# An encoder layer on eight cores: large tiles as 4 KB pieces, and new orders of work behind the first weight blocks

## What was changed

Raw and split weights, `wo_p`, `urows` and `vrows` become separate tiles of 4 KB a partition, and nearly every tile has a new address. From the 15th weight block on, the list of each engine and of the load queue stands in another order. Waits for `summed` (how many groups are summed) that stood inside the loads are replaced by a few `gate(n)` entries in the list; three waits of the gathers are gone, and a few waits are added.

```diff
-        wraw = sb("wraw", [P, RAW, D])
+        wraw = [sb(f"wraw{i}", [P, D]) for i in range(RAW)]
...
+        wo_p = [sb(f"wo_p{k}", [P, D]) for k in range(KD)]
+        urows, vrows = [sb(f"urows{i}", [P, D]) for i in range(UR)], [sb(f"vrows{i}", [P, D]) for i in range(VR)]
...
             def bias_table(n):
-                    sp.wait_ge(summed, min(group_of("k", 0, 1), group_of("v", 0, 1)))
                     sp.dma_start(bias_of(n), bias_s[i]).then_inc(bias_in[n - NP], 16)
+            def gate(n):
+                sp.wait_ge(summed, n)
+                sp.sem_inc(gated_sp, 1)
             def prompt_load(to, src, sem_):
-                sp.wait_ge(summed, NB)
             def sample_load(to, src, sem_):
-                sp.wait_ge(summed, NG)
             def prompt_out(k):
-                sp.wait_ge(summed, NB)
             def streamed(b):
-                if b < STREAM:
-                    sp.wait_ge(summed, NB)
-                elif b < SRING:
-                    sp.wait_ge(t_done, t_last([("po", half) for half in range(2)]))
-                else:
+                if b >= SRING:
                     sp.wait_ge(*stream_free(b - SRING))
             def sample_out(k):
-                sp.wait_ge(summed, NG)
...
             def up_rows(p):
-                elif p == 0:
-                    pool.wait_ge(t_done, T_AT[("qp", 2)] + 1)
             def down_rows(p):
-                pool.wait_ge(t_done, t_last([("st", 2, i) for i in range(4)]))
             def both_rows(n, j):
-                elif p >= RING // 2:
-                    pool.wait_ge(t_done, t_last([("ps", STAGES - 1, half) for half in range(2)]))
             def clear_rest():
-                pool.wait_ge(summed, NB)
+                pool.wait_ge(summed, 20)
...
             def h_square(kind):
+                if kind == "p":
+                    act.wait_ge(t_done, T_AT[("cum", 2)] + 1)
...
                 if s_ == 0:
+                    dve.wait_ge(w_lo, SPLIT_AT[38] + 1)
                     dve.tensor_copy(acc_p[:, cols], t_bank(name)).then_inc(x_taken, 1)
```

More of the change, by code:

```diff
@@ L213 @@
[L213 to L217, removed]
@@ L228 @@
[L228 to L232, removed]
@@ new lines @@
+    "total": 223744, "inv": 164384, "mixS": 129504, "mixP": 172928, "part_p": 225248, "stream0": 16512,
+    "stream1": 50752, "wo0": 149376, "wo1": 142816, "wo2": 20608, "wo3": 109024, "wo4": 225248, "wo5": 65088,
+    "wo6": 173536, "wo7": 164416, "ffn_p": 185856, "ffn_s": 213696, "wrow": 125408, "xo_p": 218336, "xo_s": 36992,
+    "hf_p": 169440, "hf_s": 138592, "hT_s": 225248, "hT_p": 225248, "junk": 41088, "junk_p": 71232, "wq0": 87424,
[5 rows of a table added]
+    "qyP": 227296, "sc_s": 133632, "rest": 185856, "sv": 224640, "si": 202176, "sif": 136320, "cand": 97920,
@@ L272, in encoder_layer @@
         h_own, rstd = sb("h_own", [P, KD, OWN_W]), sb("rstd", [P, COLS])
-        wraw = sb("wraw", [P, RAW, D])
-        w = [sb(f"w_{part}", [P, WR, D], F32R) for part in ("hi", "lo")]
-        w_first = [sb(f"first_{part}", [P, WR, D], F32R) for part in ("hi", "lo")]
+        wraw = [sb(f"wraw{i}", [P, D]) for i in range(RAW)]
+        w = [[sb(f"w_{part}{i}", [P, D], F32R) for i in range(WR)] for part in ("hi", "lo")]
+        w_first = [[sb(f"first_{part}{i}", [P, D], F32R) for i in range(WR)] for part in ("hi", "lo")]
         xp = [None, sb("xp1", [P, 2, NEAR + 2 * HALO]), sb("xp2", [P, 2, 2 * PART + 2 * HALO])]
@@ L304, in encoder_layer @@
         mixS, mixP, part_p = sb("mixS", [P, KD, P]), sb("mixP", [P, KD, CH_P]), sb("part_p", [P, D])
-        wo_p, stream, wo, wrow = sb("wo_p", [P, KD, D]), [sb(f"stream{i}", [P, STREAM, D]) for i in range(SRING // STREAM)], [sb(f"wo{k}", [P, D]) for k in range(KD)], sb("wrow", [P, D])
+        wo_p = [sb(f"wo_p{k}", [P, D]) for k in range(KD)]
+        stream, wo, wrow = [sb(f"stream{i}", [P, STREAM, D]) for i in range(SRING // STREAM)], [sb(f"wo{k}", [P, D]) for k in range(KD)], sb("wrow", [P, D])
         wrow_ffn = {kind: sb(f"ffn_{kind}", [P, D]) for kind in KINDS}
@@ L485, in load, with last_weight, store_p, store_s @@
                 sp.dma_start(to, src).then_inc(sem_, 16)
+            def gate(n):
+                sp.wait_ge(summed, n)
+                sp.sem_inc(gated_sp, 1)
+            def last_weight():
+                sp.wait_ge(p_scored, 3)
+                load(wrow[:], rows_bcast(norm_final, D), last_in)
+            def store_p():
+                sp.wait_ge(normed, 1)
+                load(out[CH_S:CH_S + CH_P, :], xo["p"][0:CH_P], stored)
+            def store_s():
+                sp.wait_ge(normed, 2)
+                load(out[0:CH_S, :], xo["s"][:], stored)
             def prompt_load(to, src, sem_):
-                sp.wait_ge(summed, NB)
                 load(to, src, sem_)
             def load_keys():
-                sp.wait_ge(t_done, t_last([("po", half) for half in range(2)]))
                 load(keys_T[:], keysT, keys_in)
             def sample_load(to, src, sem_):
-                sp.wait_ge(summed, NG)
                 load(to, src, sem_)
             def prompt_out(k):
-                sp.wait_ge(summed, NB)
-                sp.dma_start(wo_p[:, k], w_out[k]).then_inc(wo_p_in[k // HALF_K], 16)
+                sp.dma_start(wo_p[k][:], w_out[k]).then_inc(wo_p_in[k // HALF_K], 16)
             def streamed(b):
-                if b < STREAM:
-                    sp.wait_ge(summed, NB)
-                elif b < SRING:
-                    sp.wait_ge(t_done, t_last([("po", half) for half in range(2)]))
-                else:
+                if b >= SRING:
                     sp.wait_ge(*stream_free(b - SRING))
@@ L559, in _ @@
             w_use(14)
+            gate(14)
             w_use(15)
+            x_piece(2, 3)
             w_use(16)
+            x_piece(2, 1)
             x_piece(2, 0)
             w_use(17)
-            x_piece(2, 1)
             x_piece(2, 2)
             w_use(18)
-            x_piece(2, 3)
             w_use(19)
@@ L571, in _ @@
             w_use(22)
+            prompt_load(wrow_ffn["p"][:], rows_bcast(norm_ffn, D), ffn_in["p"])
             w_use(23)
             w_use(24)
+            prompt_out(4)
+            prompt_out(0)
+            streamed(7)
+            gate(17)
+            prompt_out(1)
             w_use(25)
             w_use(26)
+            streamed(6)
+            prompt_out(5)
             w_use(27)
-            streamed(1)
-            prompt_out(0)
-            prompt_out(4)
+            gate(20)
@@ L580, in _ @@
+            gate(23)
+            w_use(28)
+            prompt_out(6)
             prompt_load(xo["p"][:], x_own[:, 1], own_in["p"])
             streamed(0)
-            streamed(2)
-            streamed(3)
-            w_use(28)
-            prompt_load(wrow_ffn["p"][:], rows_bcast(norm_ffn, D), ffn_in["p"])
-            prompt_out(1)
-            prompt_out(5)
-            w_use(29)
-            prompt_out(2)
-            prompt_out(6)
-            prompt_out(3)
-            prompt_out(7)
+            prompt_out(7)
@@ L593, in _ @@
+            streamed(1)
+            gate(25)
+            prompt_out(2)
+            streamed(3)
+            gate(29)
+            w_use(29)
+            prompt_out(3)
+            streamed(2)
             w_use(30)
-            streamed(6)
+            bias_table(4)
+            gate(30)
+            streamed(5)
+            streamed(4)
             load_keys()
-            streamed(7)
-            streamed(4)
-            streamed(5)
+            streamed(15)
+            gate(31)
             streamed(11)
+            streamed(14)
@@ L600, in _ @@
+            streamed(12)
+            streamed(13)
+            streamed(8)
             streamed(9)
-            streamed(8)
+            streamed(10)
             w_use(31)
-            streamed(10)
-            streamed(13)
-            streamed(12)
-            streamed(14)
-            streamed(15)
+            gate(33)
+            bias_table(9)
             w_use(32)
             w_use(33)
+            sample_out(2)
+            gate(35)
             w_use(34)
+            w_use(35)
+            bias_table(2)
@@ L631, in _ @@
-            sample_out(3)
-            sample_load(xo["s"][:], x_own[:, 0], own_in["s"])
-            sample_load(wrow_ffn["s"][:], rows_bcast(norm_ffn, D), ffn_in["s"])
-            sample_query(0)
+            sample_out(3)
+            gate(38)
+            sample_load(wrow_ffn["s"][:], rows_bcast(norm_ffn, D), ffn_in["s"])
+            sample_out(6)
+            bias_table(6)
+            w_use(37)
+            w_use(36)
+            gate(40)
+            bias_table(5)
+            w_use(38)
@@ L635, in _ @@
+            gate(42)
+            bias_table(7)
+            sample_out(5)
+            w_use(39)
+            gate(44)
+            gate(45)
+            sample_out(4)
+            gate(47)
+            sample_out(7)
+            sample_out(0)
+            bias_table(8)
+            sample_query(0)
```

(409 more changed lines are left out.)

222 lines of the change are left out of this document (86 added, 136 removed), and 44 rows, old and new, of tables (AT, T_TABLE).

## What the kernel has to compute

```python
def trunk(x, ...):
    hm = rms_norm(x, norm_mix_w)
    x = x + parallel_mixer(hm, w_in, rpb, conv_w, conv_b, dt_bias, a_log, d_skip, ssd_norm_w, w_out)
    hf = rms_norm(x, norm_ffn_w)
    x = x + peer_ffn(hf, w_query, sub_keys, expert_u, expert_v)
    return rms_norm(x, norm_final_w)

def parallel_mixer(h, w_in, ...):
    q, k, v, z, xbc, dt_raw = jnp.split(h @ w_in, splits, axis=-1)
    att = neighbourhood_attention(q, k, v, rpb)       # 8 heads, window 8 x 16 on a grid
    ssd = ssd_bidirectional(xbc, z, dt_raw, ...)      # convolution, two scans, gate, norm
    return jnp.concatenate([att, ssd], axis=-1) @ w_out

def retrieve(xb):                                     # peer_ffn, for a block of tokens
    s = einsum('thzk,hznk->thzn', xb @ w_query, sub_keys)
    # top 16 keys of each half, top 16 of their pairs: 16 experts a head and token
    gate = jax.nn.softmax(top_s, axis=-1)
    u, v = expert_u[idx], expert_v[idx]               # 16,384 experts of 1,024
    act = gelu(einsum('td,thkd->thk', xb, u), approximate=False) * gate
    return einsum('thk,thkd->td', act, v)
```

## The kernel as it stood

| | |
|---|---|
| times | 849.01 us median of 3 (843.91 to 898.3) |
| profiled execution | 835.59 us, span of its slowest core 833.8 us |
| spans of the cores | 813.9 to 833.8 us |
| PE, DVE, ACT, POOL busy | 658.2, 500.8, 296.3, 275.4 us |
| DMA | 228.82 MB, mean 274 GB/s |
| chain that ended last | PE 42%, DMA 23%, issue 13%, DVE 9%, ACT 7%, POOL 3% |

### Profiler output for the unedited kernel

How to read it: one execution, slowest core, us unless ns; L and a number is a source line. 1 busy time by engine, 2 the same in 40 slices (tenths; PEclk the granted TensorE clock), 3 DMA queues, 4 the chain that set the end, 5 groups by cost and what they waited for, 6 DMA issues and landing times.

```text
span 833.8 us, 9388 instructions; the slowest of 8 cores (813.9 to 833.8 us)
## 1 busy us (share of the span) xinstructions
PE 658.2 (79%) x2870; PEld 429.4 (51%) x2870; DVE 500.8 (60%) x1460; ACT 296.3 (36%) x696; POOL 275.4 (33%) x230
## 2 busy tenths in 40 slices
PE   5898999988989888988158758767697677767585
PEld 5797989855679866744033424324243333423232
DVE  4589783455999785724158456583655647466343
ACT  6566764146323333442021313323223222313223
POOL 3035230000334256223214443434353343443440
PEclk9899999999989999999567998989989897998888
DMA  8353723859748779799997999999999999999993
GB/s 240 121 164 126 220 77 114 278 199 308 240 154 253 263 221 320 232 292 347 349 331 250 342 306 358 321 332 335 333 341 337 338 339 344 338 333 340 330 355 156
DMA packets 48161, 228.82 MB, mean 274 GB/s; under 512 B 6352, under 2 KB 9680, under 8 KB 31600
## 3 DMA queue, kind: packets, MB, share of 16 engines
q0 software_dynamic: 27648, 167.78, 59.4%
q1 hardware_dynamic: 20464, 60.45, 22.9%
HBM read 227.56 MB, written 0.66 MB: 274 GB/s over the span
## 4 chain that ended last, share of the span: by engine, by line
PE 42%; DMA 23%; issue 13%; DVE 9%; ACT 7%; POOL 3%; SPq 2%; another core or an unknown queue 0%; DVEq 0%; POOLq 0%; ACTq 0%
PE tr L1292 16%; PE acc L849 12%; DMA rows<-in_experts,idx 12%; DMA wraw<-in_w_in 4%; DMA xo_s<-in_x_own 3%; POOL rows L718 2%; PE acc L1271 2%; DVE junk L2471 2%; DMA vrows<-in_experts,idx_p 2%; DMA wo_p<-in_w_out 2%; ACT a L1827 2%; PE acc L854 1%; ACT diag L1833 1%; DMA stream<-in_w_query 1%; DVE cjunk L2371 1%
## 5 line engine op out<-in xcount | busy, mean ns | idle before, releaser
L1292 PE MATMUL tr<-rows,diag 128*128 128x512 f32 x512 | 265.7, 679 | 102.6 <-ACT diag L1833 100.7
L2471 DVE SCALAR_TENSOR_TENSOR junk<-rows,hf_s 128x1024 f32<-128x1024 f32 x128 | 155.3, 1225 | 150.8 <-DMA rows<-in_experts,idx 150.2
L718 POOL DMA_INDIRECT rows<-in_experts,idx x128 | 160.5, 1254 | 255.3 <-PE tr L1292 179.9
L1292 PEld LDWEIGHTS tr<-rows,diag 128*128 128x128 f32 x512 | 108.9, 218 | 248.0 <-issue 133.4
L849 PE MATMUL acc<-h_hi,w_hi 128*128 128x462 f32 (+1 forms) x272 | 107.0, 393 | 15.2 <-DVE h_lo L2115 8.3
L849 PE MATMUL acc<-h_lo,w_hi 128*128 128x462 f32 (+1 forms) x272 | 102.3, 376 | 0.0
L849 PE MATMUL acc<-h_hi,w_lo 128*128 128x462 f32 (+1 forms) x256 | 95.9, 374 | 0.0
L696 POOL DMA_INDIRECT urows<-in_experts,idx_p x32 | 39.2, 1226 | 112.7 <-DVE idx_p L2378 63.1
L849 PEld LDWEIGHTS acc<-h_hi,w_hi 128*128 128x128 f32 x272 | 53.6, 197 | 26.1 <-DVE h_lo L2115 8.3
L849 PEld LDWEIGHTS acc<-h_lo,w_hi 128*128 128x128 f32 x272 | 53.7, 198 | 3.8
L706 POOL DMA_INDIRECT vrows<-in_experts,idx_p x32 | 34.1, 1066 | 63.1 <-PE tr L1230 26.0
(11 more groups left out here) (333 smaller groups left out, 883.6 us busy)
## 6 DMA issues: line engine op xcount, KB each, us to landing
wraw<-in_w_in SPq DMA_DIRECT2D x40, 512.0 KB
stream<-in_w_query SPq DMA_DIRECT2D x16, 512.0 KB, 9.6
wq<-in_w_query SPq DMA_DIRECT2D x16, 512.0 KB, 28.1
wo_p<-in_w_out SPq DMA_DIRECT2D x8, 512.0 KB, 14.7
wo<-in_w_out SPq DMA_DIRECT2D x8, 512.0 KB, 4.9
xraw<-in_xT SPq DMA_DIRECT2D x8, 462.0 KB, 6.8
bias<-in_bias_s SPq DMA_DIRECT2D x8, 288.0 KB, 6.1
rows<-in_experts,idx POOLq DMA_INDIRECT x128, 9.2
```

The source lines that it names most:

```text
L718: pool.indirect_dma_start(out=rows[p % RING][:], out_offset=None, in_=experts, in_offset=bass.IndirectOffsetOnAxis(ap=idx[:, n, j:j + 1], ...
L1292: mm = pe.matmul(st_y[:, h * 512:(h + 1) * 512], diag[:, p % RING], rows[p % RING][:, D + h * 512:D + (h + 1) * 512], start=(p == 0), stop ...
L2471: own.add(dve.scalar_tensor_tensor(junk[:, p % 2], rows[p % RING][:, 0:D], 1.0, hf["s"][:], ALU.mult, ALU.mult, accum_out=dots[:, n, j:j + ...
```

## Expected

The prediction took a TensorE-busy front with transfer waits, then a DMA-full gather stretch of fixed length, roughly 430 us, as the bounds. Savings of 12, 7, 12 and 12 us, taken at 60% as 27 us, gave 849 to 822 us, range 798 to 846.

## On the chip

Run time went down by 1.3%.

| | before | changed |
|---|---|---|
| median of the timed runs | 846.75 us (4) | 831.36 us (4) |
| ratio, 95% interval | | 0.9868 [0.9829, 0.9907] |
| profiled execution, its slowest core | 835.59 us, 833.8 us | 829.68 us, 827.6 us |
| mean span of the eight cores | 825.9 us | 819.9 us |
| chain that ended last | PE 42%, DMA 23%, issue 13% | PE 37%, DMA 32%, issue 10% |

What follows compares the result with a forecast made beforehand.

Steps and rivals of the forecast that it cites:

- the earlier start that was to bring it: Front before the sample gathers: shorter transfer waits let the gathers begin sooner, saving 27 us.
- two regimes, the second with full DMA engines: Whole kernel: a front with TensorE busy, then 128 gathers from about 399 to 812 us, DMA 99% busy at 340 GB/s.
- it keeps its length and only shifts: Sample gather stretch: it moves the same bytes after the change, so it stays roughly 430 us and only its start moves.
- 60% of 43 us of waits as an earlier start: Front: four waits shortened by 12, 7, 12 and 12 us, 43 us together, of which 60%, given as 27 us, arrives.
- the removed wait of gather buffers 4 to 7 adds nothing: Start of the sample gathers: four gathers start earlier, but the DMA engines were full there, so no gain.
- weight blocks held back by finer gates: Front, counter-case: weight block wait grows from 12.7 to over 30 us, kernel about 868 us; slower by over 2%: 0.08.
- sum durations of a chain of waits: Front: savings on the chain's waits for output weights, query weights, down rows and residual were added to 43 us.

## Afterwards

### Why the prediction was right in direction and wrong in size

The main cause of the measured outcome: behind the first sample gather the DMA engines are full, and that stretch lasts as long as its bytes take; the change took 3.8 MB out of it, from 140.6 to 136.8 MB (mean of eight cores), by moving the prompt's row gathers and some loads ahead of it. The stretch shrank from 436.5 to 425.8 us. Its start came 4.7 us later, so the mean span fell by 6.0 us. The timed runs, which go by the slowest core, gained 1.3%, some 11 us; over 17 and 4 executions the mean span fell by 7.7 us and the slowest core stood 10.0 us above the mean instead of 13.2, which no run explains.

| kernel (means of eight cores) | first gather | moved from there on | from there to the end | moved by 400 us | span |
|---|---|---|---|---|---|
| before | 389.4 us | 140.6 MB | 436.5 us | 91.7 MB | 825.9 us |
| changed | 394.1 us | 136.8 MB | 425.8 us | 93.7 MB | 819.9 us |
| changed, five output weights and a norm row late again | 411.8 us | 136.6 MB | 424.5 us | 88.5 MB | 836.2 us |
| changed, prompt's gathers in the old order | 402.9 us | 136.8 MB | 422.9 us | 91.0 MB | 825.7 us |
| changed, 4.2 MB of extra loads in the stretch | 395.7 us | 140.8 MB | 435.7 us | 93.3 MB | 831.4 us |

In every row the bytes of the stretch over its length are 321 to 324 GB/s. So the end has two terms, the start of the gathers and the bytes behind it. Bytes moved by a fixed moment, such as 400 us, hold both: 2.0 MB more by then are 6.2 us at 322 GB/s, the 6.0 us measured.

Two parts of the change are needed, each shown by undoing it alone: with five sample output weights and a norm row issued late again the kernel was 1.6% slower than the changed one and no faster than before (ratio to before 1.0024 [0.9983, 1.0065]); with the old order of the prompt's gathers it was 1.1% slower (0.9975 [0.9934, 1.0016]). The table says how: both lost it by a later start and not by bytes behind the first gather. The two overlap, since together they make more than the gain. Both kept the separate tiles and the new addresses and were no faster than before, so these bring no gain by themselves with such orders; how the other new orders count was not tried.

The direction was right partly by luck: the earlier start that was to bring it did not come, and the stretch that was said to keep its length brought it.

Point by point:

- **Held: two regimes, the second with full DMA engines.** The forecast said that the end hangs on a stretch in which the DMA engines are busy for 99% of the time. On the slowest core they moved 340 GB/s between 600 and 700 us before and 334 after, and 4.2 MB of extra loads issued into the stretch, which no computation waits for, cost 8.9 us (4.5 to 13.2 by the intervals). The Trainium skill, "DMA: Bandwidth & Descriptors", section Specifications, gives some 358 GB/s as one core's share of the memory; these two windows stay 5 and 7% below it. Its section "Issuing engines are not separate DMA queues" says that transfers of all issuing engines run on the same 16 engines and interleave; the runs agree, as the extra loads were SyncE's and the work they delayed was GpSimd's gathers: the last gather was issued at 806.9 us instead of 794.9 (means of eight cores).
- **Failed: "it keeps its length and only shifts", because the same bytes move.** From the first gather to the end a core took 436.5 us before and 425.8 us after (means). The gathers' own 134.2 MB are fixed, but they shared the engines with 6.8 MB of other transfers before and 3.3 MB after (core 3). The shorter stretch is worth 10.7 us, which the forecast put at nothing.
- **Failed: 60% of 43 us of waits as an earlier start.** (60% of 43 us are 25.8, not 27; and four query blocks, not six, stand ahead of the gate at group 25.) The first gather came 4.7 us later on average, not 27 us earlier. The waits did change: the one for the prompt's output weights fell from 15.9 to 7.6 us, the one for the query weights only from 9.5 to 8.5, and the one for the residual (21.1 us) went. But between 150 and 400 us the chain still had seven transfers of over 5 us, 63.2 us in all, where it had five before, 77.1 us. The last group ended 7.0 us sooner, and the way from there to the first gather grew from 52.9 to 64.6 us. On core 3, before and after:

```profile
345.00:399.40 54.40, 43.98 (x249) 24.44 (x247) 24.73 (x77) 18.64 (x40) 16.42 (x16) 0.98 0.96 310
```

```profile
330.60:399.10 68.50, 53.21 (x288) 29.35 (x290) 28.13 (x90) 19.62 (x42) 18.90 (x19) 0.89 0.88 281
```

  (stretch, its us, busy us of PE, PEld, DVE, ACT and POOL with counts, granted clock, DMA share, GB/s.) TensorE has 39 more matmuls and 9.2 us more work there: five prompt stages and the start of a sixth instead of four, one head's weighting and a transposition now stand behind the last group. So part of the earlier last group is only work put behind it. TensorE is busy for 53 of 68 us, at a mean granted clock of 0.89 of 2.4 GHz instead of 0.98, so taking out a wait does not shorten the way by its full length. Taking out two of these waits alone (a bias table, a gathered row) did not move the first gather (395.4 against 394.1 us) nor the time (0.9860 against 0.9868); the chain then named a wait of 19.2 us for another weight, of which TensorE was idle for 2.2. The late start also left the DMA engines room: by 345 us the changed kernel had moved 3.6 MB more than the one before, but from 345 to 400 us it moved 1.6 MB less, at a DMA share of 0.89 against 0.99 (means of eight cores). That is what an earlier first gather could still bring; no run here brought one about.
- **Held: the removed wait of gather buffers 4 to 7 adds nothing.** Before the change GpSimd issued the fifth sample gather only when the prompt's last stage was through TensorE, and the forecast gave the removal nothing because the engines were full there. With the wait put back the kernel took 0.9835 [0.9770, 0.9900] of the kernel before, not slower than the changed one. After the change the prompt's last stage is through at about the moment at which GpSimd reaches buffer 4 (the wait held it 1.75 us, not 19.4), so the outcome held, but the reason given was not put to the test.
- **Did not come: weight blocks held back by finer gates.** The wait of 12.7 us for an input block left the list of long waits.

The step that failed first was to sum durations of a chain of waits. A chain charges a transfer from its issue to its landing, also while the waiting engine has other work: 14.6 us were charged to a row gather during which TensorE was idle for 2.9.

### What to carry to other kernels

Where a kernel ends in a stretch with full DMA engines, count for each core the bytes moved before it and the bytes left, on all cores: then a change is worth the difference of these bytes over the rate there. The moment at which the stretch starts counts as far as the engines have room before it: here 17.7 us of later start came with 5.2 MB less moved by 400 us, though only 3.1 MB of loads had been put off. The Trainium skill, "Perfetto Trace Analysis", section "Optimization Strategy", says that a kernel with several regimes can gain by interleaving them; this change is such a case, transfers of the full regime set into the one in which TensorE is the busy engine (3.6 MB more moved by 345 us), and it gained 1.3%. And before a wait in the chain is priced, read in the timeline of the engine how long that engine was idle.

### What the runs showed of the hardware

- With the DMA engines full, gathers and loads together ran at 321 to 324 GB/s a core, from the first gather to the end, in five kernels whose stretches differed by 4 MB and whose starts differed by 22 us.
- Extra bytes in a stretch with DMA engines 98 to 99% busy cost about their share: 2.1 us per MB by the timed runs, 2.4 by the mean spans, 1.1 to 3.2 by the intervals, against 3.0 at 330 GB/s.
- A 512 KB load of an output weight landed after 9.8 us at the median in the changed kernel, most issued between others, and after 21.1 us with all eight issued behind each other late. That late issue alone does this is not shown: for the kernel before, which also issued all eight together, the profile has a median of 4.9 us.
- Cores of one run differ by more than the change: their first gathers lay between 381 and 399 us before, and between 390 and 399 after.
